# Rounded keys stored twice, so that the duplicated key operand of a head is loaded by one DMA of 128 partitions

## The edit

The rounded keys get an HBM tensor of their own, `k_hi_twice` of shape (head, copy, 64, 2048), and the remainders another, `k_lo_rows`. A key tile holds two heads, so its rounded part is now stored by four DMAs (two heads, two copies) that read 64 partitions each, and its remainder by one DMA as before: five DMAs and 384 KB for a tile in place of two and 256 KB. In `load_k` the 128 partitions of `kA` come by one DMA of 1 MB, where two of 64 partitions and 512 KB brought them from the same rows. The semaphore counts follow: `k_stored` by 80 for a tile in place of 32, `k_loaded` by 48 for a head in place of 64.

```diff
-    kd = nc.dram_tensor("k_parts", (2, W, T), F32).ap()
+    k_twice_d = nc.dram_tensor("k_hi_twice", (NH, 2, HD, T), F32).ap()
+    kl_d = nc.dram_tensor("k_lo_rows", (W, T), F32).ap()
...
-                    for part, src in enumerate((k_hi, k_lo)):
-                        dst = kd[part, ct * P:(ct + 1) * P, :].rearrange("r (s t) -> r s t", t=P)[:, s0:s1 + 1:s1 - s0, :]
-                        sp.dma_start(dst, f32(src[:, idx % 2, :]).rearrange("r (s t) -> r s t", t=P)).then_inc(k_stored[idx % 2], 16)
+                    hi, lo = (f32(x[:, idx % 2, :]).rearrange("r (s t) -> r s t", t=P) for x in (k_hi, k_lo))
+                    pair = slice(s0, s1 + 1, s1 - s0)
+                    for e in range(2):
+                        for copy in range(2):
+                            dst = k_twice_d[2 * ct + e, copy].rearrange("r (s t) -> r s t", t=P)[:, pair, :]
+                            sp.dma_start(dst, hi[e * HD:(e + 1) * HD]).then_inc(k_stored[idx % 2], 16)
+                    dst = kl_d[ct * P:(ct + 1) * P, :].rearrange("r (s t) -> r s t", t=P)[:, pair, :]
+                    sp.dma_start(dst, lo).then_inc(k_stored[idx % 2], 16)
...
-                    for half in range(2):
-                        sp.dma_start(f32(kA[half * HD:(half + 1) * HD, h % 2, :]), kd[0, h * HD:(h + 1) * HD, :]).then_inc(k_loaded[h % 2], 16)
-                    sp.dma_start(f32(kB[0:HD, h % 2, :]), kd[1, h * HD:(h + 1) * HD, :]).then_inc(k_loaded[h % 2], 16)
+                    sp.dma_start(f32(kA[:, h % 2, :]), k_twice_d[h].rearrange("a r t -> (a r) t")).then_inc(k_loaded[h % 2], 16)
+                    sp.dma_start(f32(kB[0:HD, h % 2, :]), kl_d[ h * HD:(h + 1) * HD, :]).then_inc(k_loaded[h % 2], 16)
```

More of the change, by code:

```diff
@@ L602, in build @@
         FIRST_K = NP * K_TILES
+        K_STORES = 5 * 16
         FIRST_V = NP * 4
@@ L608, in first_stage_over @@
             for i in range(2):
-                eng.wait_ge(k_stored[i], 32 * FIRST_K // 2)
+                eng.wait_ge(k_stored[i], K_STORES * FIRST_K // 2)
                 eng.wait_ge(v_stored[i], 16 * NB // 2)
@@ L798, in _ @@
                     if idx >= 2:
-                        gp.wait_ge(k_stored[idx % 2], 32 * (idx // 2))
+                        gp.wait_ge(k_stored[idx % 2], K_STORES * (idx // 2))
                     gp.tensor_tensor(k_lo[:, idx % 2, :], k_sum[:, idx % 2, :], f32(k_hi[:, idx % 2, :]), ALU.subtract).then_inc(k_lo_ready, 1)
@@ L1087, in _ @@
                             if c == 0:
-                                pe.wait_ge(k_loaded[h % 2], 64 * (h // 2 + 1))
+                                pe.wait_ge(k_loaded[h % 2], 48 * (h // 2 + 1))
                                 pe.wait_ge(mask_placed, 32)
@@ L1239, in k_hi_of @@
                     if idx >= 2:
-                        act.wait_ge(k_stored[idx % 2], 32 * (idx // 2))
+                        act.wait_ge(k_stored[idx % 2], K_STORES * (idx // 2))
                     nc.scalar.activation(k_hi[:, idx % 2, :], k_sum[:, idx % 2, :], ACT.Copy).then_inc(k_hi_ready, 1)
```

## The computation

```python
qa, ka, va, za, qb, kb, vb, fb, zb, ga, gb = split_cols(h @ w_in[l], IN_SPLITS)
...
def one_block(args):
    qb, cqb, n = args
    logits = jnp.einsum('bqhd,bshd->bhqs', qb, k).astype(jnp.float32) * scale
    logits = logits + cqb[..., None] - ck
    ...
    logits = jnp.where(mask, logits, -jnp.inf)
    p = jax.nn.softmax(logits, axis=-1)
    return jnp.einsum('bhqs,bshd->bqhd', p.astype(v.dtype), v)
```

## Baseline

| | |
|---|---|
| median of 3 runs | 543.06 us (539.09 to 543.45) |
| the profiled execution | 537.33 us |
| its span, core 2 (slowest) | 535.5 us |
| spans of the eight cores | 527.5 to 535.5 us |
| PE busy | 460.9 us (86%) |
| PE weight loads | 386.0 us (72%) |
| DVE busy | 360.1 us (67%) |
| ACT busy | 254.9 us (48%) |
| POOL busy | 179.1 us (33%) |
| DMA | 96.91 MB, 61.8% of 16 engines' span on SP's queue |

### Profiler output for the unedited kernel

One profiled execution on the slowest core, in us unless ns is written; L12 is line 12 of the kernel. 1 busy time (PEld: TensorE's weight loads), 2 busy tenths in 40 slices (PEclk: granted clock), 3 DMA queues, 4 the chain that ended last, 5 costly groups with the idle time before them and its releaser, 6 DMA issues.

```text
span 535.5 us, 7517 instructions; the slowest of 8 cores (527.5 to 535.5 us)
## 1 busy us (share of the span) xinstructions
PE 460.9 (86%) x2630; PEld 386.0 (72%) x2630; DVE 360.1 (67%) x677; ACT 254.9 (48%) x481; POOL 179.1 (33%) x190
## 2 busy tenths in 40 slices
PE   2256689999999999999799999999978777999892
PEld 0234688999898988999578777787756555777662
DVE  1997686747787878656685545466758646837984
ACT  2321633515051533322734666655768836884432
POOL 2142441011111021130346745676114222348353
PEclk9996799999999999999979999999989968999997
DMA  7995447382737565322644545988999999414731
GB/s 207 325 312 191 154 138 216 90 265 81 214 124 214 127 218 163 118 84 80 196 124 159 159 135 156 232 271 207 231 236 253 291 225 228 186 49 144 240 118 78
DMA packets 47503, 96.91 MB, mean 181 GB/s; under 512 B 4373, under 2 KB 31445, under 8 KB 43606
## 3 DMA queue, kind: packets, MB, share of 16 engines
q1 hardware_dynamic: 47466, 96.43, 61.8%
HBM read 76.35 MB, written 20.07 MB: 180 GB/s over the span
## 4 chain that ended last, share of the span: by engine, by line
PE 57%; DVE 16%; DMA 12%; issue 6%; ACT 5%; POOL 3%; SPq 0%; DVEq 0%; ACTq 0%; POOLq 0%
PE ps L869 12%; PE ps L870 12%; PE ps L871 12%; PE ps L896 8%; DMA v<-v_parts 5%; PE ps L897 4%; DVE acc L1457 3%; DMA raw<-in_w_values 3%; PE ps L1115 2%; DMA xt<-in_x_t 2%; DVE ada_w L1505 2%; DMA raw<-in_w_units 2%; PE ps L1136 1%; ACT p L1387 1%; DVE raw L1776 1%
## 5 line engine op out<-in xcount | busy, mean ns | idle before, releaser
L576 POOL TENSOR_TENSOR wd_lo<-raw,wd_hi 128x512 fp32r<-128x512 f32 (+1 forms) x44 | 71.7, 1630 | 76.8 <-ACT wd_hi L1206 76.1
L896 PE MATMUL ps<-h_ring,wk_hi 128*128 128x512 f32 x224 | 79.4, 397 | 2.2 <-DVE k_sum L1490 2.2
L800 POOL TENSOR_TENSOR k_lo<-k_sum,k_hi 128x256 fp32r<-128x256 f32 x32 | 23.4, 739 | 141.6 <-ACT k_hi L1241 141.6
L576 DVE TENSOR_TENSOR wd_lo<-raw,wd_hi 128x512 fp32r<-128x512 f32 x42 | 35.1, 837 | 46.0 <-ACT wd_hi L1206 45.8
L1206 ACT ACTIVATE wd_hi<-raw 128x1024 fp32r<-128x1024 f32 x44 | 46.4, 1058 | 41.1 <-PE ps L871 34.2
L869 PE MATMUL ps<-wv_hi,h_ring 128*128 128x264 f32 (+1 forms) x224 | 63.8, 285 | 0.0
L870 PE MATMUL ps<-wv_lo,h_ring 128*128 128x264 f32 (+1 forms) x224 | 63.2, 282 | 0.0
L871 PE MATMUL ps<-wv_hi,h_ring 128*128 128x264 f32 (+1 forms) x224 | 63.2, 282 | 0.0
L897 PE MATMUL ps<-h_ring,wk_lo 128*128 128x256 f32 x224 | 62.7, 280 | 0.0
L869 PE MATMUL ps<-wd_hi,h_own 128*128 128x512 f32 (+1 forms) x144 | 58.8, 408 | 3.3 <-DVE wd_lo L576 3.1
L870 PE MATMUL ps<-wd_lo,h_own 128*128 128x512 f32 (+1 forms) x144 | 56.0, 389 | 0.0
(11 more groups left out here) (246 smaller groups left out, 1113.9 us busy)
## 6 DMA issues: line engine op xcount, KB each, us to landing
raw<-in_w_units SPq DMA_DIRECT2D x62, 512.0 KB, 5.1
ada_w<-in_ada_t SPq DMA_DIRECT2D x8, 1025.0 KB, 14.0
xt<-in_x_t SPq DMA_DIRECT2D x8, 1024.0 KB, 8.4
v_parts<-v_st SPq DMA_DIRECT2D x16, 512.0 KB, 3.9
kA<-k_parts SPq DMA_DIRECT2D x16, 512.0 KB
v<-v_parts SPq DMA_DIRECT2D x8, 1024.0 KB, 12.5
k_parts<-k_hi SPq DMA_DIRECT2D x32, 128.0 KB, 2.3
k_parts<-k_lo SPq DMA_DIRECT2D x32, 128.0 KB, 2.6
```

Source lines behind the costliest of these rows:

```text
L576: engine.tensor_tensor(lo[:, cols], raw_of(u)[:, cols], f32(hi[:, cols]), ALU.subtract).then_inc(done, 1)
L800: gp.tensor_tensor(k_lo[:, idx % 2, :], k_sum[:, idx % 2, :], f32(k_hi[:, idx % 2, :]), ALU.subtract).then_inc(k_lo_ready, 1)
L896: nc.tensor.matmul(o, wk_hi[:, k, cols], h[:, k, :], start=(k == 0), stop=False)
```

## A guess before measuring

The FoX heads were taken as bound by DMA transfers, not PE: 19.1 us ceiling less 3 left gives 16.1, less 2 for stores gives 14.1 off the 543.06 median, so 529.0 us (range 520 to 538).

## On the chip

The edit saved 1.4% of the run time.

| | before | after |
|---|---|---|
| median, these runs | 542.47 us (6 runs) | 532.39 us (6 runs) |
| ratio, 95% interval | | 0.9855 (0.9807 to 0.9904) |
| the profiled execution | 537.33 us | 533.99 us |
| its span, slowest core | 535.5 us, core 2 | 532.2 us, core 3 |
| median of cores 0 to 3, 4 to 7 | 531.2, 532.1 us | 528.0, 525.4 us |

The change makes the kernel 1.45% faster: 7.9 us by the ratio (5.2 to 10.5 by its interval; the two medians are 10.1 apart), 14.1 were forecast.

The account below looks back on a forecast made before the run.

Parts of the forecast that it names:

- partly given back: Rival: queue still fills at the gates, over 4 us of wait stays, stores cost 3 to 5; 534.5 us, chance 0.24.
- the sum: Whole kernel: profiled execution 537.33 less 16.1 in the FoX heads plus 2 for stores, 523.2 us.
- The stage is bound by transfers, and the 64-partition load costs too much per byte: FoX heads: full DMA engines, not PE, set the time; 64-partition loads run at 218 to 227 GB/s, 128-partition ones at 420.
- Its demand falls to 7.3 us: FoX heads: a head's DMA demand falls from 9.5 to 7.3 us against a pace of 9.8, leaving 2.5 us slack.
- The waits of 2.72, 1.28 and 2.18 us are gone: Sign of being right: these three PE waits for keys or values in the FoX heads vanish.
- That of 7.14 is under 4: Sign: PE's wait for the keys behind the gates falls below 4 us; 2 us taken, plus 1 us of slow clock.
- the two addings-up of the prediction: Two estimates of when the keys behind the gates land: 423.8 us (up to 4.2 us wait) and about 418 (none).
- The stores, 2 us: First stage: later landing of key stores stops PE in about four pairs, costing 2 us (bounds 0 and 5).
- The ceiling of 19.1 us: FoX heads: most to be won, 13.3 us of idle time plus 5.8 us of slow clock behind it.
- no faster: Rival: one 1 MB load runs at 225 GB/s or halves already share engines; nothing freed, 545 us, chance 0.10.
- Stores take over: Rival: store issues in the first stage do not hide, PE stops 3.2 us per pair; 549 us, chance 0.06.
- The doubt about small transfers: First stage: at the skill's 138 GB/s for 64 KB, stores would cost about 8 us, making the sum 535.

Follow-up runs that it names:

- The load alone: Kernel before with its stores kept, a head's `kA` loaded by one DMA of 128 consecutive rows (lower 64 another head's): 528.1 us, ratio 0.9793.
- the stores alone: Kernel after with its five stores per key tile, but `kA` loaded in two 64-partition halves as before: ratio 1.0056 to the kernel before.
- the last kernel: Kernel after plus three stores for the rounded part, remainder on ACT's queue, last gate store behind third head's keys, gate loads apart: 518.79 us, ratio 0.9677.
- the kernel without the remainder: Kernel after without the `kB` remainder load of heads 2 to 7, which compute with what lies in the buffer: 522.23 us, ratio 0.9724.
- two moves: Last gate tile's store put behind third head's keys, two gate loads apart: on kernel after 522.58 and 525.05 us; on kernel before no comparable time.

## Review

### Why the prediction was off in size

Forecast 529.0 (520 to 538), measured 532.39: inside the range, 7.9 us of the 14.1 gained. The total came out as the rival "partly given back" (8.6 us, 534.5) had it, with its wait behind the gates and its dearer stores, but not with the third head's wait, which that rival took as gone. Against the profiled execution the sum said 523.2 and 533.99 came; that comparison holds one execution against another, and only the medians carry it. Point by point:

- **The stage is bound by transfers, and the 64-partition load costs too much per byte: held.** The load alone gives 11.2 us; with the same order of the queue the two forms move 275 to 295 and 238 to 248 GB/s. How much too much it costs is the next point.
- **"Its demand falls to 7.3 us" against a pace of 9.8: the step that failed.** 7.3 us for a head's 2.62 MB (keys 1.05, remainder 0.52, values 1.05) is 359 GB/s. The kernel after moves 261 in that stage at a share of 0.99, that is 2.62 / 0.261 = 10.0 us per head on its slowest core. By the table above full engines would need 9.2 us in the mean of the cores, where the same measure gives 10.1 for the kernel before: a head's keys free 0.9 us, not 2.16, and of the 2.5 us of slack about 0.6 stand. The single prices were best cases. Without the remainder, keys and values take 6.2 us and not 5.0, and the remainder adds 3.0 and not 2.33 (estimates from the same table). The trace shows where: from 397 to 404 us, between two loads of values at over 390 GB/s, no microsecond is above 229, though by the order of issue the one load of keys must come in there.

```profile
396.00:397.00 1.00, 1.00 (x4) 0.50 1.29 410
397.00:398.00 1.00, 1.00 (x6) 0.50 1.06 139
399.00:400.00 1.00, 1.00 (x6) 0.81 0.73 98
403.00:404.00 1.00, 1.00 (x9) 1.00 0.92 229
404.00:405.00 1.00, 0.63 (x4) 1.00 1.02 393
```

- **"The waits of 2.72, 1.28 and 2.18 us are gone": two of three.** That of the third head grew to 4.68 on the slowest core. The prediction put it down to the full queue alone. Its keys are issued behind the gate store, at 380.92 as at 381.27 before, and no cheaper load moves that; moving the store ends the wait on every core. Why it grew is open: the order is the one of before, the keys came 13.6 us after their issue where it had been 11.6, and the load alone shows 3.0 us in the mean of the cores, about the 2.9 of before.
- **"That of 7.14 is under 4": missed, 5.45**, with 2.6 us of slow clock behind it; 3 us in all had been taken (0 to 6.5), it is 8.0. PE asked for these keys at 425.9 (419.6 forecast), and they came at 431.4; the two addings-up of the prediction, 423.8 and 418, leaned on 2.16 us freed and 4.83 us for a key load.
- **The stores, 2 us: 3.0 measured**, within the bounds. The working was looser than its result, and that it came within bounds is in part luck. An issue is 0.60 to 0.74 us where 0.55 was the upper bound, and ACT's wait grew by 24 us because it stands at 15 places and not at nine; the one wait did not grow by up to 1.6. The engines' extra work was over-priced: from 60 to 260 us the DMA share is 0.53 before and 0.61 now in the mean of the cores, 16 us more, where 0.8 us for each of 32 tiles is 26. A part of the 3 us is a wait that the prediction had not named, of PE for the sum of squares of a pair's input (line 889):

```profile
84.81 0.60 PE L889 MATMUL ps<-ones,acc 128*128 128x1 f32 x4 [1.98 <-DVE acc L1463]
```

  With the five stores this product waits 0.7 to 2.0 us on five of eight cores here, and with the stores alone 1.2 to 3.0 us on six; in the kernel before it waits on none, with the load alone on one (0.8 us), and in the last kernel, with fewer stores, on two (0.7 and 0.9). SP's queue holds the input loads behind the key stores, so this is likely the path; that was not tried by itself.
- **The ceiling of 19.1 us was right as a size.** The last kernel is 17.5 us under before (0.0323 x 542.47), without the FoX waits but with its stores; the kernel without the remainder 15.0.
- **The rival "no faster"** falls by the load alone. **"Stores take over"** falls by the stores alone: 20 issues per pair, 14 us of SP in 24, still hide.
- **The doubt about small transfers.** The new stores and their queue cost 3.0 us in all. By the Trainium skill (page "DMA: Bandwidth & Descriptors", section "Measured (HBM→SBUF, 128 partitions, SWDGE, issued from GpSimd)"), which gives 64 KB a rate of 138 GB/s, the first stage would have given up about 8 us by the prediction's estimate; the run speaks against that price for stores queued one behind the other.
- The Trainium skill gives some 358 GB/s from HBM for a core, half of what two cores share (page "DMA: Bandwidth & Descriptors", section "Where 436 GB/s comes from"). As a bound on short stretches it does not agree with 381 and 419 GB/s here, as it had not with the 420 of the earlier trace rows; over 50 us no core is above 337, so as a mean over the stage no run speaks against it.

Open: why the one load of keys and a 64-partition load together run at 98 to 229 GB/s, why gapped pieces of 4 KB lose half of what dense ones give, and why four cores fill their engines with the dense ones and four do not.

### What to carry to other kernels

Before you call freed engine time slack, divide the bytes of a stage by the rate that the trace shows over the *whole* stage: a sum of best-case transfers (7.3 us here) hides what the kinds of transfer do to each other (9.2 to 10.0). Then take each wait by itself and look at what SP issued just ahead of the load that it waits for; a cheaper load does nothing for a load that is issued late. Make room first and reorder then: in the full queue of the kernel before, two moves only handed the waits on, and with the single load the same two ended the third head's on all cores and the late one on five of eight.

### What was not expected of the hardware

- A load's shape costs its neighbours as well: with the remainder at 64 partitions full engines would move 264 to 298 GB/s, with the same bytes as 128 dense pieces 331 to 347, and as 128 pieces of 4 KB out of 8 KB rows 289 to 316 (rates over shares, estimates).
- Fewer stores for the same bytes shorten the wait for their landing: three in place of four took ACT's wait from 61.1 to 49.9 us on one core.
- A small store is not a small issue: 0.60 to 0.74 us of SP for 64 partitions by 1 KB, beside 0.33 for a load of 1 MB.
- Slow clock goes with the waits: the waits of 4.7 and 5.4 us had PE's granted clock at 0.50, its lower level of 1.2 GHz, for about 5 us behind each (2.5 at 0.50 and 6.5 at 0.82; 5.1 at 0.50); with no waits the FoX stage shows 1.00.
